# Sparse engine semaphores and a wider selection window in the list scheduler of a hybrid decoder block

## The edit

Two things change, both in the class `Sched`. `DELTA_DEFAULT` goes from 0.0 to 0.5. And `emit` first collects all waits, marks the operations that some wait names as `signal`, adds the last operation of every engine at each barrier, and numbers the marked ones alone; only these raise their engine's semaphore. Dependences, buffers, costs and DMA semaphores are as they were.

```diff
-    DELTA_DEFAULT = 0.0
+    DELTA_DEFAULT = 0.5
...
-                    else:
-                        count[e] += 1
-                        tok[i] = (("eng", e), count[e])
+                    else:
+                        r["pos"] = len(gorder[e])
+                        gorder[e].append(r)
...
+                    for e2, p in wp.items():
+                        known_pos[e][e2] = p
+                        gorder[e2][p]["signal"] = True
...
+        for e in ENGS:
+            for r in gorder[e]:
+                if r["signal"]:
+                    count[e] += 1
+                    r["val"] = count[e]
...
-                        else:
+                        elif r["signal"]:
                             if isinstance(res, (list, tuple)):
                                 res = res[-1]
-                            res.then_inc(sems[key], 1)
+                            res.then_inc(sems[("eng", ename)], 1)
```

More of the change, by code:

```diff
@@ L42, in __init__ @@
         self.n_dma = n_dma_sems
+        self._stream = {}
     def barrier(self):
@@ L156, in emit @@
             segs[op["seg"]].append(op)
-        count = {e: 0 for e in ENGS}
+        gorder = {e: [] for e in ENGS}
         dma_val = {}
         dma_rr = {e: 0 for e in ENGS}
-        known = {e: {} for e in ENGS}
-        stream = {e: [] for e in ENGS}
-        pending = {e: {} for e in ENGS}
+        known_pos = {e: {e2: -1 for e2 in ENGS} for e in ENGS}
+        known_dma = {e: {} for e in ENGS}
+        pending_pos = {e: {} for e in ENGS}
+        pending_dma = {e: {} for e in ENGS}
         for sops in segs:
@@ L166, in emit @@
             order, preds, raw = self._schedule_segment(sops)
-            tok = {}
-            extra = {}
+            rec = {}
             for e in ENGS:
@@ L171, in emit @@
                     op = sops[i]
+                    r = dict(op=op, eng=e, pos=None, signal=False, waits_pos={}, waits_dma={}, dma_tok=None)
                     if op["dma"]:
@@ L178, in emit @@
                         dma_val[key] = val
-                        tok[i] = (key, val)
-                        extra[i] = (key, prev) if prev > 0 else None
-                    else:
-                        count[e] += 1
-                        tok[i] = (("eng", e), count[e])
+                        r["dma_tok"] = (key, val)
+                        r["dma_prev"] = (key, prev) if prev > 0 else None
+                    else:
+                        r["pos"] = len(gorder[e])
+                        gorder[e].append(r)
@@ L184, in emit @@
+                    rec[i] = r
             for e in ENGS:
                 for i in order[e]:
+                    r = rec[i]
                     op = sops[i]
[L187 to L192, removed]
-                    for p in preds[i]:
[L194 to L208, removed]
+                    wp, wd = {}, {}
@@ new lines, in emit @@
+                    for e2, p in pending_pos[e].items():
+                        if known_pos[e][e2] < p:
+                            wp[e2] = p
+                    for kk, vv in pending_dma[e].items():
+                        if known_dma[e].get(kk, 0) < vv:
+                            wd[kk] = vv
+                    pending_pos[e] = {}
+                    pending_dma[e] = {}
+                    for p in preds[i]:
+                        pr = rec[p]
+                        if pr["dma_tok"] is not None:
+                            kk, vv = pr["dma_tok"]
+                            if known_dma[e].get(kk, 0) < vv and wd.get(kk, 0) < vv:
+                                wd[kk] = vv
+                        elif pr["eng"] != e or e != "pe":
+                            e2 = pr["eng"]
+                            if known_pos[e][e2] < pr["pos"] and wp.get(e2, -1) < pr["pos"]:
+                                wp[e2] = pr["pos"]
@@ new lines, in emit @@
+                    if op["dma"] and r["dma_prev"] is not None:
+                        kk, vv = r["dma_prev"]
+                        if known_dma[e].get(kk, 0) < vv and wd.get(kk, 0) < vv:
+                            wd[kk] = vv
+                    for e2, p in wp.items():
+                        known_pos[e][e2] = p
+                        gorder[e2][p]["signal"] = True
+                    for kk, vv in wd.items():
+                        known_dma[e][kk] = vv
+                    r["waits_pos"] = wp
@@ L209, in emit @@
+                    r["waits_dma"] = wd
+                    r["stream_eng"] = e
             for e in ENGS:
                 for e2 in ENGS:
-                    if e2 != e and count[e2] > 0:
-                        pending[e][("eng", e2)] = count[e2]
+                    if e2 != e and gorder[e2]:
+                        pending_pos[e][e2] = len(gorder[e2]) - 1
+                        gorder[e2][-1]["signal"] = True
                 for kk, vv in dma_val.items():
-                    pending[e][kk] = vv
+                    pending_dma[e][kk] = vv
@@ L215, in emit @@
+            self._last_rec = rec
+            for e in ENGS:
+                for i in order[e]:
+                    self._stream.setdefault(e, []).append(rec[i])
+        for e in ENGS:
+            if gorder[e]:
+                gorder[e][-1]["signal"] = True
+        count = {e: 0 for e in ENGS}
+        for e in ENGS:
+            for r in gorder[e]:
+                if r["signal"]:
+                    count[e] += 1
+                    r["val"] = count[e]
         keys = [("eng", e) for e in ENGS] + sorted(dma_val.keys())
```

25 lines of the change are left out of this document (14 added, 11 removed).

## What the kernel has to compute

```python
h = rmsnorm(x, norm_mix_g)
z, xbc, dt_raw, glu = split(h @ w_in)
xs, Bm, Cm = split(silu(causal_depthwise_conv(xbc, width=4)))
y = ssd_chunked(xs, softplus(dt_raw + bias), A, Bm, Cm) + D * xs     # chunks of 128 tokens, a state is carried
y = grouped_rmsnorm(y * silu(z))
u = causal_depthwise_conv(a * sigmoid(g), width=31)                  # a, g = split(glu)
u = silu(layernorm(u))
x = x + concat(y, u) @ w_out
x = x + cross_attention(rmsnorm(x), rmsnorm(mem))                    # 4 heads, 256 memory tokens
x = x + (silu(hf @ w_gate) * (hf @ w_up)) @ w_down                   # hf = rmsnorm(x), 2816 hidden
out = rmsnorm(x)
```

## Baseline

| | before |
|---|---|
| median of 3 runs | 2012.62 us (2011.55 to 2021.48) |
| the profiled execution's own time | 2017.61 us |
| its span on the slowest core (core 3) | 2016.1 us |
| spans of the 8 cores | 1994.5 to 2016.1 us |
| granted TensorE clock, mean of core 3 | 0.902 of full speed |
| ScalarE table loads | 76 |

### One profiled run, no edit

The page is one execution under the profiler, slowest core; times in us unless marked ns, Lnnn a source line. Parts: engine busy times, 40 slices in busy tenths (PEclk is TensorE's granted clock), DMA queues, the critical chain, the costliest instruction groups (busy, mean ns, idle before and its releaser), DMA issues.

```text
span 2016.1 us, 25572 instructions; the slowest of 8 cores (1994.5 to 2016.1 us)
## 1 busy us (share of the span) xinstructions
PE 1599.0 (79%) x8654; PEld 772.4 (38%) x8654; DVE 1077.6 (53%) x1447; ACT 767.8 (38%) x1344; POOL 104.8 (5%) x78
## 2 busy tenths in 40 slices
PE   3687887888788643969789694179976999999997
PEld 1344333444444323434334241134433444444442
DVE  3344436778677856676758474124324434333457
ACT  4566655646655223241331302355346111111126
POOL 1011111001000010000000000100000000000000
PEclk9889998999999675979989797589997999999999
DMA  9601100111011119103030201970017042130303
GB/s 215 130 32 43 43 22 1 64 64 53 32 33 44 52 65 186 41 21 105 21 105 0 84 1 63 258 118 1 1 28 119 1 63 42 22 48 1 47 8 160
DMA packets 63951, 122.76 MB, mean 61 GB/s; under 512 B 5072, under 2 KB 37968, under 8 KB 63824
## 3 DMA queue, kind: packets, MB, share of 16 engines
q0 software_dynamic: 40352, 39.36, 13.5%
q1 hardware_dynamic: 23472, 81.77, 12.1%
HBM read 135.31 MB, written 25.17 MB: 80 GB/s over the span
## 4 chain that ended last, share of the span: by engine, by line
PE 63%; DVE 10%; ACT 9%; issue 7%; DMA 7%; another core or an unknown queue 2%; POOL 0%; DVEq 0%; SPq 0%; ACTq 0%; POOLq 0%
PE PS L321 62%; ACT sb_sq L305 2%; DMA sb_Wag<-w_in 2%; DVE sb_y L310 2%; PE PS L333 2%; ACT L305 1%; DMA sb_xbb<-xr 1%; DVE sb_t L310 1%; DMA sb_xta<-x_prev 1%; DVE sb_hb L310 1%; ACT sb_pre L305 1%; DVE sb_xtc L310 1%; ACT sb_hT L305 1%; DMA sb_gains<-gbc 1%
## 5 line engine op out<-in xcount | busy, mean ns | idle before, releaser
L310 DVE TENSOR_TENSOR sb_x_res<-sb_x_res,PS 128x512 f32<-128x512 f32 x224 | 153.1, 687 | 136.2 <-PE PS L321 130.8
L321 PE MATMUL PS<-sb_hT,sb_Wa 128*128 128x512 bf16 x720 | 188.7, 414 | 23.3 <-ACT sb_pre L305 8.9
L305 ACT ACTIVATE sb_sg<-PS 128x512 bf16<-128x512 f32 x88 | 52.4, 597 | 345.1 <-PE PS L321 345.0
L321 PE MATMUL PS<-sb_wd,sb_aT 128*128 128x512 bf16 x704 | 172.0, 379 | 3.8 <-DVE sb_x_res L310 2.6
L333 PE MATMUL PS<-sb_ident,sb_hb 128*128 128x128 bf16 x664 | 62.7, 253 | 140.9 <-DMA sb_gains<-gbc 27.5
L321 PE MATMUL PS<-sb_hfT,sb_wg 128*128 128x512 bf16 x704 | 169.4, 385 | 1.0 <-ACT sb_sg L305 1.0
L321 PE MATMUL PS<-sb_hfT,sb_wu 128*128 128x512 bf16 x704 | 163.5, 379 | 0.0
L321 PE MATMUL PS<-sb_uT,sb_diag 128*128 128x512 bf16 x736 | 161.8, 379 | 0.0
L321 PE MATMUL PS<-sb_hT,sb_Wag 128*128 128x512 bf16 (+1 forms) x640 | 133.4, 373 | 29.4 <-DMA sb_Wag<-w_in 20.9
L310 DVE SCALAR_TENSOR_TENSOR sb_accv<-sb_uT,sb_fw,sb_accv 128x512 f32<-128x512 bf16 x224 | 151.2, 746 | 3.5 <-DVE sb_accv L310 0.5
L310 DVE TENSOR_TENSOR sb_aT<-PS,sb_sg 128x512 bf16<-128x512 f32 x88 | 60.8, 691 | 151.0 <-PE PS L321 150.9
(11 more groups left out here) (144 smaller groups left out, 2319.9 us busy)
## 6 DMA issues: line engine op xcount, KB each, us to landing
sb_xta<-x_prev SPq DMA_DIRECT2D x16, 512.0 KB, 8.3
sb_xtc<-x_own SPq DMA_DIRECT2D x16, 512.0 KB, 3.7
sb_xta<-x_own SPq DMA_DIRECT2D x16, 512.0 KB, 3.7
xr<-sb_xtc SPq DMA_DIRECT2D x16, 512.0 KB, 2.6
sb_xtb<-x_own SPq DMA_DIRECT2D x16, 512.0 KB, 4.6
sb_xbb<-xr SPq DMA_DIRECT2D x16, 512.0 KB, 4.8
xr<-sb_xbb SPq DMA_DIRECT2D x16, 512.0 KB, 2.9
sb_x_res<-xr SPq DMA_DIRECT2D x16, 512.0 KB, 19.7
```

Source lines behind the costliest of these rows:

```text
L305: self.S.add("act", lambda e: e.activation(**kw), r, w, cost=c, tset=self.TSETS.get(kw["func"]))
L310: self.S.add("dve", lambda e: getattr(e, opname)(**kw), r, w, cost=c)
L321: ins = e.matmul(out=o, lhsT=l, rhs=rh, start=st, stop=sp)
```

## Expected

TensorE, busy 79% of the span and carrying 63% of the chain, was taken as the bound, with time won only where it idles. Terms summed to -24.6 us from the 2012.6 median: 1988 us, range 1970 to 2022.

## Timing with the edit

The edit hardly moved the run time (-0.44%).

| | before | after |
|---|---|---|
| median of the runs, us | 2015.0 (23 runs) | 2007.99 (23 runs) |
| ratio | | 0.9956, 95% interval 0.9937 to 0.9974 |
| profiled execution: time / span of the slowest core | 2017.61 / 2016.1 | 2002.57 / 2000.7 |
| spans of the 8 cores in it | 1994.5 to 2016.1 | 1972.6 to 2000.7 |
| table loads of the slowest core | 76 | 90 |

The ratio makes -8.9 us (0.0044 x 2015). Forecast were -24.6. The result is faster with certainty, by a third of the forecast, and at 0.44% within what I had called no change.

What follows compares the result with a forecast made beforehand.

Steps and rivals of the forecast that it cites:

- Semaphores, 0: All stages: fewer semaphore raises at instruction ends change nothing; 0 us, ends -3.1 and 0.
- Starts, -10.9 and -7.5: Start of SSD stage, -10.9 us by ScalarE's new order; start of conformer stage, -7.5 by history matmuls behind a late transpose.
- The 7.2 us for the Silu: SSD start: Silus move ahead of a square waiting for its tile, so TensorE's whole wait of 7.2 us goes.
- The 3.7 for dt: SSD start: dt moves ahead of a square that waited 3.65 us for its tile; -3.7 us.
- The rival that a DMA hides them: Both starts come to 0 because what no longer waits for ScalarE waits for the next tile; 2006 us, chance 0.22.
- Layer norms, -5: Four layer norms: Ln ahead of the copy of `sb_hT`, so the table load starts earlier; -5 us, ends -8 and 0.
- Cross-attention, -3: VectorE's `sb_hb` moves behind the `sb_oT` products TensorE waited 5.3 us for; -3 us, ends -5.3 and +1.
- Own half, -8: SSD stage, 300 to 700: the 17.6 us wait for `sb_SUlo` goes, eight new 0.98 us waits come; ends -17.6, +8.
- the order holds TensorE up: Window lets operations pass ready ones, stalling in-order TensorE; 40 new waits of 0.98 us give 2027 us, chance 0.17.
- Table loads, +4.7: ScalarE, all stages: 14 more loads of 1.283 us, counted at a chain share of 0.27; ends 0, +18.
- Feed-forward, middle, +3.8: At macro tile changes three halves follow each other on two banks, so TensorE waits 0.17 or 0.38 us each; +3.8 us.
- End, +1.3: Feed-forward end: close pairs +2.0, late output copies 1.85, two output scalings off the last adds -2.5; ends -3, +6.

Runs made afterwards that it cites:

- the fastest kernel: Changed kernel with window 0.1 on TensorE, 0.5 elsewhere in the first three stages; in feed-forward 0.5 on ScalarE, 0 elsewhere: ratio to before 0.9802, median 1973.4 us.
- the third bank: Changed kernel, order kept on every engine, feed-forward down projection rotating over three PSUM banks instead of two: ratio to before 0.9913, feed-forward 496.2 us instead of 504.1.

## Review

### Why the prediction was right or wrong

1988 us were forecast; 2008.0 is inside the range (1970 to 2022), the direction is right, the size is not: -8.9 instead of -24.6.

- **Semaphores, 0: no gain, as forecast, but not quite 0.** 139 fewer signals, and 5609 more, both left every stretch as it was but the own half, where TensorE's waits stayed and its clock did not. With the window at 0 the sparse signals went with +3.4 us (1.0 to 5.8 by the interval), outside the ends of -3.1 and 0.
- **Starts, -10.9 and -7.5: size near (-14.1 and -10.1), mechanism in part.** The 7.2 us for the Silu went as forecast. The 3.7 for dt did not go that way: dt still stands behind a square that waits 3.99 us for its tile, and TensorE waits 5.93 us near it. On core 3 the waits fell by 11.2 us. At the conformer's start I credited TensorE's new order, but the window on TensorE alone leaves 76.2 us and ScalarE's alone gives 67.8. The rival that a DMA hides them fell, though the number of the result, 2008, is near the 2006 it gave: a number that agrees isn't a mechanism.
- **Layer norms, -5: right in sum** (-5.6), with one misreading: I took 1.0 back because the copy of `sb_hT` would fall between load and `sb_unT`, but a copy stood there before too (890.46); the first norm came 2.8 us earlier. **Cross-attention, -3: a little high** (-1.8, and none of it in the part with `sb_oT`: the wait for it is 5.7 now, 5.3 before).
- **Own half, -8: wrong, and the step of the miss.** I took the wait that would go (17.6 for `sb_SUlo`) as the measure and left eight new ones. It fell by 3, and waits of up to 4.1 us for `sb_sz` came up; all waits from 300 to 700 made 85.6 us, not 69, above the 77 that I had named as the sign of being wrong. +8.3 was just past the upper end (+8) that I had worked out. The rival "the order holds TensorE up" was this mechanism, priced at 0.98 us a wait: the window on TensorE alone costs 29.9 us, about what 2027 us asked for there (-8 + 39 = 31), had the window on the other engines not brought back 21.6. I had given it 0.17, and had treated "the window" as one thing where it was four, one for each engine.
- **Table loads, +4.7: the term doesn't exist as I built it.** A share of the chain for an average load says nothing on the next 14. 18 more, placed by the scheduler, go with the fastest kernel; placed ahead of the Silus that TensorE waits for, each costs 1.5 us, more than its own 1.28.
- **Feed-forward, middle, +3.8: right** (+4.6), and shown by the third bank. **End, +1.3: mis-sized.** +4.8 up to the last matmul and +3.3 behind it, less 2.3 at the stage's start. I had the late squares but credited two output scalings (-2.5) that were not on the path, and missed that the table load would move behind the last square.

The own half's miss could have been weighed before: where TensorE is 80% busy, a window that takes it off ready work can win little and lose much, just as from 1600 to 1970, where the prediction said so.

### What to carry to other kernels

Judge a change of a scheduler's rule for each engine by itself. On an engine that is nearly full and in order, letting a "more important" operation pass up to 0.5 us ahead of a ready one bought nothing by itself and cost 29.9 us in the own half, 17.3 of them as waits; with 0.1 there was no such loss, and on the engines with slack the 0.5 gained 37 us in the mean of the cores. And the number of table loads is no cost by itself: where each stands decides.

### What I had not expected of the hardware

TensorE's clock is a cost behind the pauses. The same order with the same 95.7 us of waits took 423.4 and 427.2 us, with 92 and 103 us of the stretch at 1.2 GHz; and 28 forced table loads lengthened the waits by 26.9 us but the own half by 41.4, with 48.6 us more at 1.2 GHz. A wait of TensorE in such a stretch, 75 to 80% busy, must be priced above its own length, though not by a fixed factor: the stretch grew by 1.5 times the added waits here (41.4/26.9), by 1.7 with the window on TensorE alone (29.9/17.3) and by 1.2 in the changed kernel (8.3/6.8).
